# Weight units streamed through two issuing engines: odd units from place ten on by ScalarE's queue, even ones by SyncE's

## What was changed

SyncE keeps units 0 to 9, all even units and the last one. ScalarE issues the odd units from 11 to 121: at the end of its own work for place `u`, it waits until unit `u` is done and issues unit `u + 10`. The number of DMAs, their bytes, the ring and the conditions on which a place is free stay.

```diff
@@ sync
-                if u >= RING:
+                if u >= RING and u % 2 == 0:
                     sp.wait_ge(unit_done, u - RING + 1)
-                if u < U_END - 1:
+                if u < U_END - 1 and (u < RING or u % 2 == 0):
                     sp.dma_start(w_st[:, u % RING, :], w_stream[u]).then_inc(w_loaded[u % RING], 16)
@@ scalar
                 for what, n in AFTER.get(u, ()):
                     task(what, n)
+                v = u + RING
+                if v < U_END - 1 and v % 2:
+                    act.wait_ge(unit_done, u + 1)
+                    act.dma_start(w_st[:, v % RING, :], w_stream[v]).then_inc(w_loaded[v % RING], 16)
```

## What the kernel has to compute

```python
h = rms_norm(x, pre_norm_g)
proj = h @ w_in                      # q, k, v, z of two attentions, f, ga, gb
y_a = forgetting_attention(q_a, k_a, v_a, log_f) * silu(z_a) @ w_o_fox
y_b = sliding_window_sink_attention(rope(q_b), rope(k_b), v_b, sinks) * silu(z_b) @ w_o_swa
merged = sigmoid(g_a) * y_a + sigmoid(g_b) * y_b
x = x + rms_norm(merged @ w_out, post_norm_g)
x = x + sigmoid(x @ w_ple_gate) * (p @ w_ple)
```

## Baseline

| | before |
|---|---|
| median of 3 runs | 415.62 us (413.18 to 442.23) |
| profiled execution, its own time | 410.88 us |
| its span on the slowest core | 409.0 us (the eight cores: 401.1 to 409.0) |
| TensorE matmul busy | 367.3 us, 90% |
| VectorE, ScalarE, GpSimd busy | 101.7, 104.7, 30.4 us |
| DMA moved, mean rate | 132.10 MB, 323 GB/s |
| share of the one hardware queue | 95.2% of 16 engines |
| chain that ended last | PE 78%, DMA 15% |

### Its profile

How to read it: one execution, slowest core, us unless ns; L and a number is a source line. 1 busy time by engine, 2 the same in 40 slices (tenths; PEclk the granted TensorE clock), 3 DMA queues, 4 the chain that set the end, 5 groups by cost and what they waited for, 6 DMA issues and landing times.

```text
span 409.0 us, 5464 instructions; the slowest of 8 cores (401.1 to 409.0 us)
## 1 busy us (share of the span) xinstructions
PE 367.3 (90%) x2236; PEld 216.4 (53%) x2236; DVE 101.7 (25%) x238; ACT 104.7 (26%) x222; POOL 30.4 (7%) x36
## 2 busy tenths in 40 slices
PE   0295999999999999999999999999999977767895
PEld 0174865667467468474759466568434423323532
DVE  3558042360413250412050202050000200000301
ACT  4814045071413341313150313241111100000200
POOL 3895000000000000000000000000000000000000
PEclk9997899999999999999999999999999999999789
DMA  7999999999999998999999999999999999999990
GB/s 211 324 332 340 349 343 345 342 314 339 344 341 338 323 345 264 300 316 303 335 345 344 286 325 346 344 333 349 346 345 342 328 333 349 344 342 349 345 346 32
DMA packets 19175, 132.10 MB, mean 323 GB/s; under 512 B 2128, under 2 KB 2640, under 8 KB 3664
## 3 DMA queue, kind: packets, MB, share of 16 engines
q1 hardware_dynamic: 19152, 131.76, 95.2%
HBM read 131.49 MB, written 0.26 MB: 322 GB/s over the span
## 4 chain that ended last, share of the span: by engine, by line
PE 78%; DMA 15%; POOL 2%; DVE 2%; issue 1%; ACT 1%; DVEq 0%; POOLq 0%
PE acc L821 38%; DMA w_st<-w_stream 14%; PE acc L825 9%; PE acc L826 9%; PE acc L827 8%; PE tp L893 6%; POOL chunk L421 2%; DMA own_sb<-x_own 1%; PE sc L915 1%; PE sc L925 1%; PE yv L952 1%; PE tp L989 1%; PE tp L1026 1%; DVE window L589 1%; PE yv L942 1%
## 5 line engine op out<-in xcount | busy, mean ns | idle before, releaser
L821 PE MATMUL acc<-w_st,h_own 128*64 128x512 f32 x512 | 121.3, 607 | 0.0
L821 PEld LDWEIGHTS acc<-w_st,h_own 128*64 128x64 f32 x512 | 33.6, 138 | 56.5 <-issue 54.2
L825 PE MATMUL acc<-hT,w_hi 128*128 128x256 f32 x160 | 47.6, 297 | 4.3 <-DVE w_lo L583 4.3
L583 DVE TENSOR_TENSOR w_lo<-w_st,w_hi 128x512 fp32r<-128x512 f32 x72 | 45.8, 698 | 12.8 <-ACT w_hi L453 12.7
L826 PE MATMUL acc<-hT,w_hi 128*128 128x256 f32 x160 | 46.1, 288 | 0.0
L827 PE MATMUL acc<-hT,w_lo 128*128 128x256 f32 x160 | 45.9, 287 | 0.0
L821 PE MATMUL acc<-w_st,gates 128*64 128x512 f32 x128 | 31.0, 601 | 13.1 <-DMA w_st<-w_stream 12.1
L893 PEld LDWEIGHTS tp<-fold,chunk 128*128 128x128 f32 x256 | 30.9, 191 | 21.9 <-issue 21.9
L453 ACT ACTIVATE w_hi<-w_st 128x512 fp32r<-128x512 f32 x72 | 39.3, 619 | 12.1 <-DMA w_st<-w_stream 6.6
L825 PEld LDWEIGHTS acc<-hT,w_hi 128*128 128x128 f32 x160 | 31.6, 198 | 9.8 <-issue 9.8
L825 PE MATMUL acc<-w_hi,hT 128*128 128x256 f32 x128 | 36.6, 286 | 0.0
(11 more groups left out here) (143 smaller groups left out, 247.5 us busy)
## 6 DMA issues: line engine op xcount, KB each, us to landing
w_st<-w_stream SPq DMA_DIRECT2D x121, 1024.0 KB, 13.4
w_st<-w_stream SPq DMA_DIRECT2D x4, 512.0 KB, 19.2
xr<-x_rest SPq DMA_DIRECT2D x2, 768.0 KB, 9.0
own_sb<-x_own SPq DMA_DIRECT2D x1, 538.5 KB, 5.6
small_sb<-small SPq DMA_DIRECT2D x1, 256.0 KB, 10.3
out_y<-gated SPq DMA_DIRECT2D x2, 128.0 KB, 1.8
values_mem<-w_f SPq DMA_DIRECT2D x1, 64.0 KB, 13.0
p_sb<-p_own SPq DMA_DIRECT2D x1, 64.0 KB, 13.6
```

Of the source, the lines that this page charges most:

```text
L583: dve.tensor_tensor(w_lo[:, u % RING, piece(i)], w_st[:, u % RING, piece(i)], w_hi[:, h % PARTS, piece(i)].bitcast(F32), ALU.subtract).the ...
L821: return pe.matmul(out_[rows, :], lhs, w_st[:, u % RING, cols], start=first, stop=last)
L825: pe.matmul(out_, lhs[0], rhs[0], start=start, stop=False)
```

## Timing with the edit

Change in run time: +1.5%.

The changed kernel takes 419.65 us (median of 6 runs, 418.11 to 420.29) against 412.85 us (6 runs) of the kernel before: a ratio of 1.0152, 95% interval 1.0117 to 1.0187, so 6.3 us more. The eight cores of the kernel before lie as far apart (401.1 to 409.0 us) as these two kernels do, so means over all eight stand beside the main readings.

What follows compares the result with a forecast made beforehand. The prediction took TensorE as the bound from about 60 to 317 us and the DMA-bound weight stream from 320 us; two small costs gave 415.6 + 1 + 1 = about 417.5 us, stated as 417 us, range 409 to 426.

Steps and rivals of the forecast that it cites:

- Two limits in turns, TensorE to 317 us and the transfers from 320 us on: Whole kernel: TensorE never idle from about 60 to 317 us; from 320 us weight transfers bound it, DMA engines full at 343 GB/s.
- The stretch behind unit 114: End of the kernel: after the last units of `out` and unit 114 arrive, a nearly fixed stretch follows, gate units included.
- Nothing to gain from two queues: Weight stream: SyncE was not late and DMA engines mostly full, so no gain except a better rate, which no row shows.
- ScalarE 1 to 2 us late, costing 0 to 3 us: ScalarE issues after its folds and exponentials; where the queue is short this adds 0 to 3 us DMA idle, mostly hidden.
- Neighbouring units land together, and unit 113 lands beside unit 114, +1 us: Two queues share the engines, so neighbours land together, not 3.1 us apart; unit 113's 1.9 us of matmuls comes behind both.
- The step that failed: Queue state: 13.4 us from issue to landing, some four units in flight, was said to hide most of ScalarE's lateness.
- The way out on the other side: Whole stream: two queues feed the engines better, 350 instead of 342 GB/s, saving 8 to 9 us, to 407; over 2% faster 0.13.

## Review

### Why the time was forecast rightly and its reason was not

The kernel got 6.3 us slower, 1.52% (1.17 to 1.87%), because for its first 60 us the weights arrived out of the order in which TensorE needs them. At the first issue by ScalarE, at 28.9 us, SyncE's queue still held units 4 to 10. ScalarE's queue was empty. Once its first packets ran, the 16 DMA engines took them from both queues by halves (123 packets of 8 KB for ScalarE's and 126 for SyncE's from 34 to 40 us), so unit 11 landed 11.8 us after its issue and unit 10, issued 10 us before it, 40.6 us after its own. Unit 9, a heavy one that ScalarE must first split, landed at 55.8 us instead of 45.5. TensorE lost 4 us between 20 and 60 us (busy 31.67 instead of 35.72 on the slowest cores, 32.1 instead of 36.7 in the mean of the eight), and the granted clock, which had been 1.00 from 60 to 100 us, was 0.96 there after the waits. That the cause is this overtaking, and not the second queue as such, is shown by two runs that part the 56 units: with only the 15 odd units 11 to 39 on ScalarE's queue the kernel took 1.52% more (0.68 to 2.36%, three runs), and with the 51 odd units from 21 on it took 0.25% more (0.03 to 0.47%). The second of these differs from the change in five issues. Nor is it that ScalarE issues late or is held up by its wait for TensorE: with its timing and that wait kept and every unit on SyncE's queue, the ratio was 0.999.

How 4 us at 60 us are still there at 416 us: up to about 300 us TensorE has no idle time in which to catch up, so all that follows comes later (unit 20 was issued at 69.4 instead of 65.1 us, unit 87 at 288.4 instead of 283.9). The mean of the eight cores shows it most plainly: unit 20 was issued at 68.0 instead of 62.1 us, unit 88 at 288.9 instead of 283.0, so the 68 units between took 220.9 us in both kernels. Meanwhile the ring is full of weights that TensorE has not reached, places come free late, and the DMA engines, which are the limit of the last 90 us, move 314 instead of 338 GB/s from 100 to 140 us. From 20 to 140 us that is (341 + 335 + 338) x 40 against (333 + 331 + 314) x 40, 40.6 MB against 39.1, or some 4 us of their work at 340 GB/s. Summed over the stretches from the start to 370 us it is 121.8 against 119.5 MB, or nearly 7 of the 7.3 us by which the slowest core is later. It is not made good: the last weights land at 408.8 instead of 401.2 us, and the kernel ends 7.5 us after them, as it did before (7.8).

Point by point:

- *The forecast*: 417 us within 409 to 426, no move beyond 2%. Measured 419.65 us against a kernel before of 412.85 us; the forecast had started from 415.6 us, a median of three runs. Its increase was 2 us, the measured one 6.3 us. So the time fell near the forecast partly by luck: the start was 2.8 us too high, the cause that made the loss stood in no term of the sum, and a range of 17 us covered both.
- *Two limits in turns, TensorE to 317 us and the transfers from 320 us on*: this held, and it is what carries an early loss of either one to the end. The stretch behind unit 114 (for `p @ w_ple`), which was to be nearly fixed, grew from 30.8 to 32.0 us, because TensorE now waited for transfers up to unit 121.
- *Nothing to gain from two queues*: held. From 330 to 370 us, with full DMA engines, the rate on the slowest core was 343 GB/s with 51 units on the second queue, and 343 in the kernel before. The Trainium skill, "Trainium Kernel Development and Optimization", section Key Constraints, has DMAs from several engines run on the same 16 DMA engines, with only issue time to be saved; the rates agree.
- *ScalarE 1 to 2 us late, costing 0 to 3 us*: mis-sized; nothing of it can be measured. With one queue and ScalarE's timing kept, the ratio was 0.999 (0.9967 to 1.0014), so 0.6 us at most.
- *Neighbouring units land together, and unit 113 lands beside unit 114, +1 us*: it did not happen. They landed at 381.9 and 384.3 us (375.3 and 378.2 before). When both queues are equally long they take turns with about 2 to 4 us between landings.
- *The step that failed*: the prediction took the 13.4 us from issue to landing, the median, as the state of the queue, "some four units in flight". Up to 28 us there are seven to ten: the same line of the trace gave 29.9 us as the maximum, and the units issued at 12.4 and 16.4 us had 29.9 and 29.1. Even the late chain, which the prediction quoted, had transfers of 26.84 and 28.64 us. A second queue that starts empty is served within some 4 us (issue at 28.9, first packet at 33.1 us), and it is the long one that pays. The prediction asked how late the moved transfers would be, and not how late they would make the others.
- *The way out on the other side*, 350 GB/s from better fed engines: it did not come. The rate was 333 GB/s from 330 to 370 us in the changed kernel, 343 before.

What stays open: the 0.25% of cost in the run with 51 units on the second queue, whose interval nearly touches zero. From 330 to 370 us the slowest cores had 343 and 338 GB/s in two kernels with one queue, and 333, 333 and 343 in three with two; over all eight cores the means were 343, 341 and 339 in three with one queue at that time, and 337, 339, 340 and 341 in four with two. Whether two queues lower the rate by a per cent is not shown by one profiled execution of each. And with the turns taken from unit 1 on, the kernel took 1.01% more instead of the 0.6% at most that was expected; early units overtook one another there too, and 3 us of the loss were there when unit 20 was issued, but that this is all of it wasn't shown. With all units from 10 on issued by ScalarE, the 4.03% more was above the 1.2% expected; how much of it is order, and how much ScalarE's timing, wasn't separated.

### What to carry to other kernels

A queue is an order as much as a path. Before transfers are moved to another queue, look up how many are waiting in the old one at that moment (issue to landing by place in the program, not by its median) and ask which of those are needed first; move from a place where the backlog is short, or leave the prologue's stream whole. Where a consumer has no idle time, a few us of starvation at the start are still there at the end, as here.

### What the runs showed of the hardware

- Two hardware queues with work share the 16 DMA engines by halves, whatever the length of each: counted in the changed kernel's trace from 34 to 40 us, 123 packets of 8 KB started for ScalarE's queue and 126 for SyncE's, though the latter held seven units and the former one or two. The Trainium skill, "DMA: Bandwidth & Descriptors", section Queues, rings and completion order, has each engine go round between the queue rows that have work, a packet at a time. The trace agrees, with the 11.8 us of unit 11 beside the 40.6 us of unit 10.
- The first transfer on an empty queue was not taken up at once: in the changed kernel it was issued at 28.9 us and its first packet started at 33.1 us, with the engines busy for the other queue in between. Unit 17, issued at 56.0 us when that queue had run empty again, waited 3.9 us. In the five experiments with a second queue ScalarE's first transfer waited 3.3 to 7.3 us on the slowest core. The reason is not shown.
- TensorE's granted clock fell after it had waited for weights. In the changed kernel, 4 us at a time:

```profile
48.00:52.00 4.00, 3.21 (x20) 1.44 (x17) 0.00 (x0) 0.37 (x1) 0.00 (x0) 1.00 0.99 319
52.00:56.00 4.00, 3.20 (x8) 0.86 (x8) 0.00 (x0) 0.09 (x1) 0.00 (x0) 0.60 1.01 352
...
60.00:64.00 4.00, 4.00 (x24) 4.00 (x24) 0.74 (x4) 1.88 (x3) 0.00 (x0) 0.62 1.04 330
64.00:68.00 4.00, 4.00 (x34) 3.58 (x35) 0.00 (x0) 0.47 (x2) 0.00 (x0) 1.00 0.98 320
```

A mean of 0.60 is part of the stretch at the lower level, 1.2 of 2.4 GHz, and the rest at the upper. The heavy unit's first dozen products from 60.5 us on started 0.21 us apart, and those from 63.1 us on 0.12 us, so the wait cost about 1 us more once it was over. This is no mark of the change alone: on the slowest core of the kernel before, after a wait of 4.3 us, the 26 products from 37.4 to 43.1 us stood 0.21 us apart, which by the same count cost 2.4 us.

```profile
40.00:44.00 4.00, 4.00 (x24) 4.00 (x23) 0.00 (x0) 0.00 (x0) 0.00 (x0) 0.61 0.98 332
```
